# Expert results gated at eviction and added into the residual rows by the storing DMA

### Which function is being tuned?

```python
h = h + mix
# moe(): top 4 of 32 experts, gates = softmax of the four logits
logits = x @ w_router + b_router
top_val, top_idx = lax.top_k(logits, TOP_K)
gates = jax.nn.softmax(top_val, axis=-1)
...
def expert_block(args):
    xb, e = args                       # 128 rows of one expert, padded
    hid = xb @ w_gu[e] + b_gu[e]
    return clamped_swiglu(hid) @ w_dn[e] + b_dn[e]
...
out = jnp.zeros((n + 1, d)).at[row_tok].add(ys * row_gate[:, None])
h = h + out[:n]
gate = jax.nn.sigmoid(rmsnorm(h, g_ple) @ w_ple_gate)
h = h + gate * (ple @ w_ple_proj)
y = rmsnorm(h, g_final)
```

### Which lines change?

- `slot_table` has three numbers per slot: token, destination row, and the index of the (token, choice) pair. The destination is now the token's own row in `h_rows`; unused slots get a row of their own behind the 520 real ones, and are no longer left out of the store.
- The gates go to DRAM (`gate_rows`). For each block GpSimd reads the table's rows (`look`, ahead of `fetch`) and gathers the 128 gates into one column; ScalarE scales by it as it evicts.
- The store adds into `h_rows` (`compute_op=ALU.add`). The last block has tiles of its own (`y_last`, second gate column), so its eviction waits for no store; its store waits for the one before.
- The tail reads only `h_rows`, tile by tile, after the last store; `add_experts` is gone.
- The bias product has 96 rows in float32r: high, low and high part of the gates against high, high and low part of `b_down`. It moves to other banks and another place in TensorE's order; the splits of the gate weights move on ScalarE and VectorE.

```diff
-    h_rows = dram("h_rows", [TOK, D], F32)
-    expert_rows = dram("expert_rows", [TOPK * TOK, D], F32)
-    slot_table = dram("slot_table", [TABLE, 2], I32)
+    h_rows = dram("h_rows", [TOK + TABLE, D], F32)
+    gate_rows = dram("gate_rows", [TOK, TOPK], F32)
+    slot_table = dram("slot_table", [TABLE, 3], I32)
...
# SyncE
+            sp.dma_start(gate_rows[0:SEQ, :].rearrange("(t p) k -> p t k", p=P), gates[:, 0:NT, :]).then_inc(gates_stored, 16)
+            sp.dma_start(gate_rows[SEQ:TOK, :], gates[0:NS, NT, :]).then_inc(gates_stored, 16)
...
-            sp.dma_start(b_down[:], b_dn[0]).then_inc(b_down_landed, 16)
             down(nb - 1)
+            for i in range(3):
+                sp.dma_start(b_down[i * E:(i + 1) * E, :], b_dn[0]).then_inc(b_down_landed, 16)
...
-            sp.dma_start(h_in[:, 0:NT, :], h_rows[0:SEQ, :].rearrange("(n p) d -> p n d", p=P)).then_inc(h_in_landed, 16)
...
             sp.wait_ge(y_stored, 16 * nb)
-            sp.dma_start(y_in[0][:, 0:2, :], y_by_token[0:P, 0:2, :]).then_inc(y_first_landed, 16)
-            sp.dma_start(y_in[0][:, 2:TOPK, :], y_by_token[0:P, 2:TOPK, :]).then_inc(y_in_landed[0], 16)
-            for t in range(1, TILES):
-                if t >= 2:
-                    sp.wait_ge(moe_ready, t - 1)
-                sp.dma_start(y_in[t % 2][0:ROWS[t]], rows_of(y_by_token, t)).then_inc(y_in_landed[t % 2], 16)
+            for t in range(TILES):
+                sp.dma_start(h_in[0:ROWS[t], t, :], rows_of(h_rows, t)).then_inc(h_part_landed[t], 16)
...
# GpSimd
+            def look(b):
+
                 pool.dma_start(idx_out[:], slot_table[bass.ds(b * P, P), :] if not isinstance(b, int)
                                else slot_table[b * P:(b + 1) * P, :]).then_inc(idx_out_landed, 16)
                 pool.wait_ge(idx_out_landed, 16 * (b + 1))
+                pool.sem_inc(indices_seen, 1)
+                pool.indirect_dma_start(gate_col[:, 0:1], None, gate_of_pair, bass.IndirectOffsetOnAxis(idx_out[:, 2:3], 0),
+                                        bounds_check=last_gate, oob_is_err=False).then_inc(gate_landed, 16)
+
+            def store(b):
+
                 pool.wait_ge(y_ready, b + 1)
                 pool.sem_inc(indices_seen, 1)
-                pool.indirect_dma_start(expert_rows, bass.IndirectOffsetOnAxis(idx_out[:, 1:2], 0), y_sb[:], None,
-                                        bounds_check=last_row, oob_is_err=False).then_inc(y_stored, 16)
+                pool.indirect_dma_start(h_rows, bass.IndirectOffsetOnAxis(idx_out[:, 1:2], 0), y_sb[:], None,
+                                        bounds_check=last_row, oob_is_err=True, compute_op=ALU.add).then_inc(y_stored, 16)
                 pool.wait_ge(y_stored, 16 * (b + 1))
...
+            look(0)
             fetch(3)
             store(0)
             with pool.Fori(2, nb - 1) as b:
                 bias(b + 1)
+                look(b - 1)
                 fetch(b + 2)
                 store(b - 1)
+            look(nb - 2)
+            pool.dma_start(idx_in[:], slot_table[bass.ds((nb - 1) * P, P), :]).then_inc(idx_in_landed, 16)
+            pool.wait_ge(idx_in_landed, 16 * (nb + 1))
+            pool.sem_inc(indices_seen, 1)
+            pool.indirect_dma_start(gate_col[:, 1:2], None, gate_of_pair, bass.IndirectOffsetOnAxis(idx_in[:, 2:3], 0),
+                                    bounds_check=last_gate, oob_is_err=False).then_inc(last_gate_landed, 16)
             store(nb - 2)
-            store(nb - 1)
+            pool.wait_ge(y_ready, nb)
+            pool.sem_inc(indices_seen, 1)
+            pool.indirect_dma_start(h_rows, bass.IndirectOffsetOnAxis(idx_in[:, 1:2], 0), y_last[:], None,
+                                    bounds_check=last_row, oob_is_err=True, compute_op=ALU.add).then_inc(y_stored, 16)
...
# ScalarE, y_out
+                act.wait_ge(gate_landed, 16 * (b + 1))
...
-                    last = nc.scalar.activation(y_sb[:, s * CB:(s + 1) * CB], bank[:, first_bank + s, :], ACT.Copy)
+                    last = nc.scalar.activation(y_sb[:, s * CB:(s + 1) * CB], bank[:, first_bank + s, :], ACT.Copy,
+                                                scale=gate_col[:, 0:1])
...
# VectorE, tail
             def add_bias(t):
                 R = ROWS[t]
-                if t == 0:
-                    dve.wait_ge(h_in_landed, 32)
+                dve.wait_ge(h_part_landed[t], H_PART[t])
                 dve.wait_ge(bdn_done, t + 1)
-                mine(nc.vector.tensor_tensor(h_in[0:R, t, :], h_in[0:R, t, :], two_banks(4, R), ALU.add), h_biased)
-
-            def add_experts(t):
...
+                mine(nc.vector.tensor_tensor(h_in[0:R, t, :], h_in[0:R, t, :], two_banks(bias_bank(t), R), ALU.add), h_biased)
...
# TensorE, tail
             def down_bias(t):
-                pe.wait_ge(turned_read, t + 1)
+                pe.wait_ge(pT_lo_ready, t + 1)
                 if t == 0:
-                    pe.wait_ge(b_down_landed, 16)
+                    pe.wait_ge(wg_lo_ready, 2)
                     pe.wait_ge(y_ready, nb - 1)
+                elif t == 1:
+                    pe.wait_ge(emb_ready, TILES)
                 else:
-                    pe.wait_ge(h_biased, t)
+                    pe.wait_ge(h_biased, t if t == NT else t - 1)
                 for j in range(2):
-                    last = nc.tensor.matmul(bank[0:ROWS[t], 4 + j, :], gT[t % NT][:, 0:ROWS[t]], b_down[:, j * CB:(j + 1) * CB],
+                    last = nc.tensor.matmul(bank[0:ROWS[t], bias_bank(t) + j, :], gT[t % NT][:, 0:ROWS[t]], b_parts[:, j * CB:(j + 1) * CB],
                                             start=True, stop=True)
...
             project(0)
-            down_bias(1)
             turn_inputs(4)
             project(1)
-            down_bias(2)
             project(2)
-            down_bias(3)
             project(3)
             turn_f(0)
-            down_bias(4)
             project(4)
             for t in range(TILES):
+                if t == 0:
+                    pe.wait_ge(fT_hi_ready, 1)
+                    down_bias(1)
                 gate_product(t, 0)
+                if t <= 2:
+                    down_bias(t + 2)
                 if t + 1 < TILES:
                     turn_f(t + 1)
                 gate_product(t, 1)
```

More of the change, by code:

```diff
@@ L208, in hybrid_layer @@
     sink64 = at("sink64", [NS * H, 1], F32, small + 768)
-    nowhere = at("nowhere", [P, 2 * TABLE // P], I32, small + 832)
-    behind = small + 832 + 2 * TABLE // P * 4
+    nowhere = at("nowhere", [P, TABLE // P, 3], I32, small + 832)
+    behind = small + 832 + 3 * TABLE // P * 4
     behind += -behind % 32
@@ L584, in hybrid_layer @@
     ones_r = scratch("ones_r", [P, P], F32R)
-    idx_in = scratch("idx_in", [P, 2], I32)
-    idx_out = scratch("idx_out", [P, 2], I32)
+    idx_in = scratch("idx_in", [P, 3], I32)
+    idx_out = scratch("idx_out", [P, 3], I32)
+    gate_col = scratch("gate_col", [P, 2], F32)
     assert o <= LATE, (o, LATE)
@@ L629, in hybrid_layer @@
     ple_in = at("ple_in", [P, NT, PLE], F32, RAW + 5 * HALF_B)
-    b_down = at("b_down", [E, D], F32, RAW + 5 * HALF_B + NT * PLE * 4)
+    b_down = at("b_down", [3 * E, D], F32, RAW + 5 * HALF_B + NT * PLE * 4)
+    b_parts = at("b_parts", [3 * E, D], F32R, BIAS)
+    SECOND, THIRD = slice(E, 2 * E), slice(2 * E, 3 * E)
     gain_pT = at("gain_pT", [P, KC], F32, BIAS + 2 * D * 4 - 64)
-    gain_f = at("gain_f", [P, D], F32, BIAS)
+    gain_f = at("gain_f", [P, D], F32, RAW + 5 * HALF_B + NT * PLE * 4)
     ple_in_s = at("ple_in_s", [NS, PLE], F32, BIAS + D * 4)
-    y_in = [at(f"y_in_{i}", [P, TOPK, D], F32, x) for i, x in enumerate((RAW + 10 * HALF_B, XG))]
     o = SPLIT
@@ L653, in hybrid_layer @@
     o = BIAS + D * 4 + PLE * 4
-    gT = [scratch(f"gT_{i}", [E, P]) for i in range(NT)]
+    gT = [scratch(f"gT_{i}", [3 * E, P], F32R) for i in range(NT)]
     f_stat = scratch("f_stat", [P, 8 * TILES])
@@ L658, in hybrid_layer @@
     b_down_landed, h_in_landed, ple_landed = sem("b_down_landed"), sem("h_in_landed"), sem("ple_landed")
-    y_in_landed, y_first_landed = [sem(f"y_in_landed_{i}") for i in range(2)], kv_rest_landed
+    gates_stored, gate_landed, last_gate_landed = sem("gates_stored"), sem("gate_landed"), sem("last_gate_landed")
+    h_part_landed = [h_in_landed, x_res_landed[1], x_res_landed[2], x_res_landed[3], kv_rest_landed]
+    H_PART = [16, 32, 32, 32, 32]
     wg_hi_ready, wg_lo_ready, h_biased, emb_ready = sem("wg_hi_ready"), sem("wg_lo_ready"), sem("h_biased"), sem("emb_ready")
     turned_in, turned_read, pT_lo_ready, bdn_done = sem("turned_in"), sem("turned_read"), sem("pT_lo_ready"), sem("bdn_done")
-    moe_ready, f_ss, fT_banked, fT_hi_ready, fT_lo_ready = (sem(n) for n in (
-        "moe_ready", "f_ss", "fT_banked", "fT_hi_ready", "fT_lo_ready"))
+    f_ss, fT_banked, fT_hi_ready, fT_lo_ready = (sem(n) for n in (
+        "f_ss", "fT_banked", "fT_hi_ready", "fT_lo_ready"))
```

(72 more changed lines are left out.)

17 lines of the change are left out of this document (9 added, 8 removed).

### What does the profiler show before the change?

How to read it: one execution, slowest core, us unless ns; L and a number is a source line. 1 busy time by engine, 2 the same in 40 slices (tenths; PEclk the granted TensorE clock), 3 DMA queues, 4 the chain that set the end, 5 groups by cost and what they waited for, 6 DMA issues and landing times. The chain is left out here.

```text
span 1488.1 us, 21072 instructions
## 1 busy us (share of the span) xinstructions
PE 1427.0 (96%) x6853; PEld 1164.6 (78%) x6853; DVE 1240.8 (83%) x1060; ACT 1040.4 (70%) x978; POOL 198.7 (13%) x270
## 2 busy tenths in 40 slices
PE   6989896899999999999999999999999999999996
PEld 5768685688888888888888888888888888888674
DVE  5337846899998999999999999899999999998976
ACT  5458523577777777777777777777777777777654
POOL 4100013311111111111111111111111111110000
PEclk9999997899999999999999999999999999999998
DMA  8113424899999999999999999999999999998631
GB/s 311 47 66 104 170 86 157 321 414 402 379 380 365 388 367 372 385 386 356 375 380 364 374 375 371 373 371 378 375 377 374 377 369 386 366 373 293 237 134 44
DMA packets 109065, 465.89 MB, mean 313 GB/s; under 512 B 19450, under 2 KB 25090, under 8 KB 76266
## 3 DMA queue, kind: packets, MB, share of 16 engines
q1 hardware_dynamic: 93978, 446.03, 78.7%
q0 software_dynamic: 14912, 18.94, 3.8%
q10 hardware_dynamic: 144, 0.52, 0.1%
HBM read 457.50 MB, written 24.96 MB: 324 GB/s over the span
## 5 line engine op out<-in xcount | busy, mean ns | idle before, releaser
L1702 DVE TENSOR_TENSOR pair_lo<-w_slot,pair_hi 128x2048 fp32r<-128x2048 f32 x384 | 870.7, 2289 | 100.1 <-ACT pair_hi L1217 100.1
L1217 ACT ACTIVATE pair_hi<-w_slot 128x2048 fp32r<-128x2048 f32 x384 | 737.4, 1922 | 237.3 <-PE bank L2376 167.3
L2373 PE MATMUL bank<-pair_hi,xg_hi 128*128 128x512 f32 x1024 | 278.9, 394 | 1.8 <-issue 1.8
L2373 PE MATMUL bank<-pair_hi,xg_lo 128*128 128x512 f32 x1024 | 274.8, 390 | 0.0
L2376 PE MATMUL bank<-pair_lo,xg_hi 128*128 128x512 f32 x1024 | 274.0, 389 | 0.0
L2373 PEld LDWEIGHTS bank<-pair_hi,xg_hi 128*128 128x128 f32 x1024 | 190.6, 189 | 47.9 <-issue 10.0
L2373 PEld LDWEIGHTS bank<-pair_hi,xg_lo 128*128 128x128 f32 x1024 | 192.8, 188 | 40.8
L2376 PEld LDWEIGHTS bank<-pair_lo,xg_hi 128*128 128x128 f32 x1024 | 192.4, 188 | 40.0
L2394 PE MATMUL bank<-pair_hi,aT_hi 128*128 128x512 f32 x496 | 135.7, 395 | 0.0
L2399 PE MATMUL bank<-pair_lo,aT_hi 128*128 128x512 f32 x496 | 133.0, 390 | 0.0
L2394 PE MATMUL bank<-pair_hi,aT_lo 128*128 128x512 f32 x496 | 132.9, 390 | 0.0
(11 more groups left out here) (354 smaller groups left out, 1452.6 us busy)
## 6 DMA issues: line engine op xcount, KB each, us to landing
w_slot<-in_w_gu SPq DMA_DIRECT2D x256, 1024.0 KB, 7.1
w_slot<-in_w_dn SPq DMA_DIRECT2D x128, 1024.0 KB, 7.1
raw<-in_w_in SPq DMA_DIRECT2D x3, 2048.0 KB, 14.9
y_in<-expert_rows SPq DMA_DIRECT2D x3, 2048.0 KB, 11.2
raw<-in_w_o SPq DMA_DIRECT2D x2, 2048.0 KB, 8.6
raw<-in_w_ple_gate SPq DMA_DIRECT2D x2, 2048.0 KB, 12.7
uq<-in_x_prompt SPq DMA_DIRECT2D x4, 512.0 KB, 8.3
x_rows<-in_x_prompt SPq DMA_DIRECT2D x4, 512.0 KB, 5.9
```

The source lines that it names most:

```text
L1217: nc.scalar.activation(pair_hi[pair(b, k)][:], w_slot[k + down][:], ACT.Copy).then_inc(hi_ready, 1)
L1702: mine(nc.vector.tensor_tensor(pair_lo[pair(b, k)][:], w_slot[k + down][:], pair_hi[pair(b, k)][:].bitcast(F32), ALU.subtract), lo_ready)
L2373: nc.tensor.matmul(bank[:, n, :], x[:, c, :], w_hi[:, n * CB:(n + 1) * CB], start=False, stop=False)
```

### What were the times without the change?

| | |
|---|---|
| time, median of 3 runs | 1491.74 us (1491.29 to 1493.24) |
| profiled execution, its own time | 1489.73 us |
| its span | 1488.1 us |
| PE (TensorE) busy | 1427.0 us, 96% |
| DVE (VectorE) busy | 1240.8 us, 83% |
| ACT (ScalarE) busy | 1040.4 us, 70% |
| POOL (GpSimd) busy | 198.7 us, 13% |
| read from HBM, written | 457.50 MB, 24.96 MB |

### What was expected?

TensorE was taken to bound the kernel, busy throughout the expert loop; with the loop's additions fitting GpSimd's slack, the end's -7 +2 +1, about -4 us, gave 1487.5 us, range 1484 to 1526.

### What happened to the run time?

The kernel now needs 7.5% more time.

The changed kernel is slower: 1604.36 us median (1601.58 to 1606.5, 4 runs) against 1492.49 us (1491.29 to 1495.42, 4 runs). The ratio is 1.0749, with a 95% interval of 1.0728 to 1.0769.

The account below looks back on a forecast made before the run.

Parts of the forecast that it names:

- The gate gather spends 1.1 us of it.: Expert loop, GpSimd's chain: the added gather of gates takes 1.1 us of about 4 us of slack per block.
- about 4 us of slack: Expert loop, GpSimd: an index read takes 5.65 us with its issue, so the gather could have gone about 4 us earlier.
- an adding store that grows by less than 3 us: Expert loop: the store, 9.51 us after its issue before, may grow by less than 3 us without TensorE seeing it.
- The strongest way to slower: Expert loop: adding store grows 5 us, GpSimd's chain outlasts TensorE's block by 2 us, time near 1530 us; slower had 0.41.
- 17 absorbed by prefetching: Expert loop, slower case: some 17 us of the 2 us overrun in 30 blocks is absorbed by prefetching.
- The end of the kernel: After the expert loop: changes of -7, +2 and +1 on TensorE make the end about 4 us shorter.
- the five bias products: End, TensorE: each falls from 1.98 to about 0.5 us as two single-pass products, 7 us of work less.
- the first tile's transposes: End: they start at about 1407 instead of 1414.01 us, after last store, row read (about 1405) and bias addition.
- the embedding eviction: End: the last tile's eviction now stands before the second tile's bias product and costs TensorE some 2 us.

### Why was the prediction wrong?

**What set the outcome.** The gather of 128 gates that the change adds to each expert block costs 114.5 us, more than the 112 us that the change lost: with it alone left out of the loop the kernel took 1489.84 us, against 1604.36 with it and 1492.04 before. Most of that is one cycle. VectorE subtracts weights in runs of four, both operands in SBUF, without a gap. GpSimd comes to the gather inside such a run and in 28 of 31 blocks finishes issuing it 0.96 us after the run; the issue takes 6.1 us on average. ScalarE waits for the gates before it evicts and splits the next weights, and TensorE runs dry for up to 4.2 us in a block. Gaps of about 0.1 us in VectorE's run, and nothing else changed, brought the time to 1532.71 us. Taking ScalarE's wait away brought 1530.40 us.

**The step that failed: "The gate gather spends 1.1 us of it."** The prediction gave GpSimd about 4 us of slack in a block, and put the gather at 1.1 us of that, the size that indirect issues have in the kernel before (1.06 and 1.11 us in the block it looked at). In the new place the same kind of issue measured 6137 ns. In the kernel before, 29 of the 32 row gathers come when VectorE clamps the up part out of PSUM, and take 1.07 us; the one that came inside a weight subtraction took 2.00 us and ended 0.94 us after it, a sign that could have been read. A cost was carried from one phase of the block to another.

**The wait was not seen at all.** The prediction counted what GpSimd spends and left out that ScalarE now waits in every block for a transfer that GpSimd starts late. ScalarE's idle time ahead of the eviction was 0.3 us before and 246.8 us after. With the gather issued at the same point of GpSimd's program but not waited for, 74 of the 112 us were gone.

**The serial chain and the store.** The prediction said that an adding store that grows by less than 3 us would not show. At the median that held, at its edge: with the gather alone left out, the adding store landed 11.6 us after its issue, where the store before took 8.9, and the kernel was level with the one before (ratio 1.0008, 0.9975 to 1.0041), though in its slowest execution (1508.87 us) TensorE waited 17.0 us for the bias rows that GpSimd loads. With the gather in, the slack is gone even where nothing waits for the gates: GpSimd's blocks are then 37.12 us against 35.13, TensorE waits 32.8 us for bias rows, and the addition costs some 14.5 us (1530.40 us, one run, against 1515.88 with a store that overwrites). So some 38 of the 112 us are the chain's; the gather's issue took 1.80 us on average even there, not 1.1.

**The strongest way to slower was named with the wrong cause.** It had the adding store lengthen GpSimd's chain until that outlasts TensorE's block, and the time end near 1530 us. With a store that overwrites, the changed kernel still took 1592.16 us, and in the changed kernel TensorE waited 80.2 us for ScalarE's weight splits and 0.1 us for GpSimd's bias rows: not the length of the chain set the block, but the cycle through the gather. One term of it came out: GpSimd's block grew from 35.13 to 39.57 us, 133 us in 30 blocks, of which some 16 did not reach the time; the prediction had 17 absorbed by prefetching.

**The end of the kernel was right.** It was put at about 4 us shorter and measured 4.9, and its parts hold as far as they were measured: the five bias products take 0.6 to 0.7 us (0.5 forecast) in place of 1.9 to 2.0; the first tile's transposes come 6.7 us earlier, at 1407.4 us on the time line of the kernel before (1407 forecast); and TensorE waits 1.95 us for the embedding eviction before the second bias product (2 forecast).

**What stalls cost besides.** TensorE's idle time grew by 83.0 us and its busy time by 33.8 us. The second part is not work: after an idle time of 3.9 us its granted clock was 0.55 for 3.4 us. Over the span the mean granted clock was 0.984 before and 0.964 after; 1488.1 x 0.016 = 23.8 and 1604.9 x 0.036 = 57.8 us of full clock are lost by that, and the difference of 34.0 us is, as an estimate, the whole growth of the busy time. No term of the prediction had it.

### What carries over to other kernels?

An indirect DMA's issue time depends on its place: before one is moved or added on GpSimd, look at what VectorE does at that moment, and price it by rows of that phase. An operand that a busy engine must now wait for is a new edge in the block's cycle; follow it once around. Fetching it a block earlier would be one way out; it was not tried here. When one engine's saving is taken up by its own next wait (the shorter store made the gather's issue longer), the engine may be no limit by itself, but a part of a cycle.

### What did the runs show of the hardware that was not expected?

- An indirect DMA's issue on GpSimd was held while VectorE ran `tensor_tensor` on two operands in SBUF: 30 of 31 issues ended 0.94 to 0.97 us after the end of such an instruction, the longest after 9.7 us. The hold lasts over instructions that follow each other without a gap, mostly to the end of the run; with gaps of about 0.1 us between them the mean issue fell from 6.1 to 2.1 us. Of this the Trainium skill says, on the page "SBUF — State Buffer", section "Who interferes with whom", that a VectorE instruction with two SBUF inputs contends with a GpSimd instruction that reads SBUF; its section "Summary: rules for kernel authors" adds that the second of the two to issue is blocked until the first finishes. The trace agrees, with the 0.94 to 0.97 us above. The first of these sections also reports that `tensor_tensor` did not stall a DMA, and infers as the reason that writing descriptors needs the write side of the shared ports, where `tensor_tensor` takes only the read side; for the indirect DMA here the measurement says otherwise (6.1 us against 1.1 us beside a subtraction that reads PSUM).
- A direct DMA issued by GpSimd in the same place was not held: 30 of 31 began inside such a subtraction, the mean was 557 ns and the longest 562.
- The stores' issues were held in the same way. In the kernel before, 22 of 32 began inside a weight subtraction and took 1.30 us on average, the others 1.03; in the kernel after, 30 of 31 did and took 3.00. Clear of such subtractions an adding store's issue took 1.6 us and an overwriting one's 1.0, so the addition is the smaller part of that growth.
- A semaphore increment that GpSimd's program has behind an indirect DMA was seen by VectorE at 941.64 us, before the record of that DMA's issue began (941.73): it doesn't say that the issue is done.
- TensorE's granted clock was 0.55 for 3.4 us after 3.9 us of idle time, and 0.99 behind that; by the estimate above such stretches make up some 34 us of this kernel's loss.
